# Taking the filler matmuls out of TensorE's program in a two-layer encoder trunk

**Profiler page.** How to read it: one execution, slowest core, us unless ns; L and a number is a source line. 1 busy time by engine, 2 the same in 40 slices (tenths; PEclk the granted TensorE clock), 3 DMA queues, 4 the chain that set the end, 5 groups by cost and what they waited for, 6 DMA issues and landing times.

```text
span 1760.0 us, 29249 instructions
## 1 busy us (share of the span) xinstructions
PE 1726.7 (98%) x10676; PEld 1526.7 (87%) x10676; DVE 1420.3 (81%) x1701; ACT 1220.3 (69%) x1521; POOL 46.7 (3%) x71
## 2 busy tenths in 40 slices
PE   7999999999999999999999999999999999999997
PEld 7989999999998999978888888888888888788886
DVE  5888865454558897689899899899899898898996
ACT  5587654444447865477778878877778787887784
POOL 1120000000002100000000000000000000000000
PEclk9999999999899999999999999999999999999998
DMA  9455554556354444379999999999999999999993
GB/s 317 154 156 161 170 179 147 180 173 194 115 168 147 152 151 155 109 275 372 353 338 374 342 343 384 334 352 373 343 346 365 339 359 369 333 370 346 337 380 143
DMA packets 206382, 470.59 MB, mean 267 GB/s; under 512 B 8048, under 2 KB 12448, under 8 KB 206304
## 3 DMA queue, kind: packets, MB, share of 16 engines
q1 hardware_dynamic: 203504, 462.89, 74.4%
q0 software_dynamic: 2688, 6.54, 1.6%
q10 hardware_dynamic: 112, 0.08, 0.0%
HBM read 468.42 MB, written 1.06 MB: 267 GB/s over the span
## 4 chain that ended last, share of the span: by engine, by line
PE 93%; DVE 3%; issue 2%; ACT 2%; DMA 0%; ACTq 0%; SPq 0%; DVEq 0%
PE bank L1240 28%; PE bank L1242 27%; PE bank L1241 27%; PE bank L1507 1%; DVE wlo L798 1%; PE bank L1495 1%; PE bank L1364 1%; PE bank L1317 1%; PE bank L1395 1%; ACT whi L695 1%; PE bank L1380 1%; PE bank L1333 1%; PE bank L1325 1%; PE bank L1533 1%; PE bank L1534 0%
## 5 line engine op out<-in xcount | busy, mean ns | idle before, releaser
L798 DVE TENSOR_TENSOR wlo<-raw,whi 128x1024 fp32r<-128x1024 f32 x878 | 1037.3, 1221 | 225.1 <-ACT whi L498 150.8
L695 ACT ACTIVATE whi<-raw 128x1024 fp32r<-128x1024 f32 x672 | 695.7, 1061 | 130.9 <-PE bank L1242 130.9
L1240 PE MATMUL bank<-whi,act 128*128 128x512 f32 x1344 | 531.1, 395 | 9.4 <-DVE wlo L798 7.6
L1242 PE MATMUL bank<-whi,act 128*128 128x512 f32 x1344 | 523.8, 390 | 0.0
L1241 PE MATMUL bank<-wlo,act 128*128 128x512 f32 x1344 | 523.8, 390 | 0.0
L1240 PE MATMUL bank<-hhi,whi 128*128 128x256 f32 x1200 | 344.7, 287 | 0.9 <-DVE wlo L798 0.4
L1241 PE MATMUL bank<-hlo,whi 128*128 128x256 f32 x1200 | 340.0, 283 | 0.0
L1242 PE MATMUL bank<-hhi,wlo 128*128 128x256 f32 x1200 | 340.0, 283 | 0.0
L1240 PEld LDWEIGHTS bank<-whi,act 128*128 128x128 f32 x1344 | 252.4, 188 | 67.3 <-DVE wlo L798 15.4
L498 ACT ACTIVATE whi<-raw 128x1024 fp32r<-128x1024 f32 x206 | 215.0, 1057 | 129.9 <-PE bank L1242 129.9
L1242 PEld LDWEIGHTS bank<-whi,act 128*128 128x128 f32 x1344 | 252.3, 188 | 53.5
(11 more groups left out here) (184 smaller groups left out, 1315.9 us busy)
## 6 DMA issues: line engine op xcount, KB each, us to landing
raw<-in_moe_w SPq DMA_DIRECT2D x336, 1024.0 KB, 7.2
raw<-in_w_in SPq DMA_DIRECT2D x50, 1024.0 KB, 5.1
raw<-in_ffn_w SPq DMA_DIRECT2D x33, 1024.0 KB, 5.1
raw<-in_w_o SPq DMA_DIRECT2D x8, 1024.0 KB, 5.1
raw<-in_wb_w_out SPq DMA_DIRECT2D x4, 1024.0 KB, 5.3
raw<-in_na_w_out SPq DMA_DIRECT2D x4, 1024.0 KB, 5.3
raw<-in_conv_w_out SPq DMA_DIRECT2D x4, 1024.0 KB, 5.5
bias<-bias_scratch POOLq DMA_DIRECT2D x16, 192.0 KB, 4.4
```

Of the source, the lines that this page charges most:

```text
L695: sc.activation(whi[:, s * PIECE:(s + 1) * PIECE], raw[:, r:r + PIECE], ACT.Copy).then_inc(hi_ready, 1)
L798: dv.tensor_tensor(wlo[:, w], raw[:, r:r + PIECE], whi[:, w].bitcast(F32), ALU.subtract).then_inc(lo_ready, 1)
L1240: pe.matmul(out, ahi, bhi, start=first, stop=False, skip_group_check=True)
L1242: return pe.matmul(out, alo, bhi, start=False, stop=last, skip_group_check=True)
```

**Old kernel.**

- time, median of 3: 1759.74 us (1758.15 to 1760.1)
- profiled execution, its span: 1760.0 us
- TensorE busy: 1726.7 us, 98% of the span
- VectorE, ScalarE busy: 1420.3 us (81%), 1220.3 us (69%)
- chain that ended last: PE 93%, DVE 3%, issue 2%, ACT 2%
- DMA: 470.59 MB, mean 267 GB/s
- filler matmuls: 98, in 196 records

**Computes.**

```python
for layer in range(2):
    h = rmsnorm(x, attn_norm_g[layer])
    z = h @ w_in[layer]                                   # 1024 -> 6400
    za, zbq, zbk, zbv, zc, zg = split(z)
    y_a = conv_mixer(za, ...)                             # GLU, depthwise conv of 31, LayerNorm, silu, 512 -> 1024
    y_b = window_attention(zbq, zbk, zbv, ...) @ wb_w_out[layer]
    y_c = neighbourhood_attention(zc, ...) @ na_w_out[layer]
    g = sigmoid(zg + gate_b[layer])
    x = x + (g[0] * y_a + g[1] * y_b + g[2] * y_c) @ w_o[layer]
    hf = rmsnorm(x, ffn_norm_g[layer])
    if layer == 0:
        x = x + swiglu(hf, ffn_w1, ffn_w3, ffn_w2)        # width 2816
    else:
        x = x + moe_swiglu(hf, ...)                       # top 2 of 8 experts, width 3584
```

**Patch.** Every `warm` step is taken out of the lists of both layers, the two direct calls in the router stage are taken out, and the helper goes with them. No other instruction and no wait is changed.

```diff
-    norm = lambda n: do("roots", n) + do("warm", 3) + do("spread", n) + do("warm", 9) + do("norm", n)
+    norm = lambda n: do("roots", n) + do("spread", n) + do("norm", n)
...
-        first = do("warm", 6) + [x for h in "01" for kind in ("square", "sumsq") for x in do(kind + h, "rms1")]
+        first = [x for h in "01" for kind in ("square", "sumsq") for x in do(kind + h, "rms1")]
...
-            + do("warm", 8) + nxt(0) + blk("ck", *do("sums", "cqs"), *do("roots", "cqs"), *apply(0))
+            + nxt(0) + blk("ck", *do("sums", "cqs"), *do("roots", "cqs"), *apply(0))
...
-            + do("square1", "rms2") + do("warm", 6) + do("sumsq1", "rms2") + norm("rms2"))
+            + do("square1", "rms2") + do("sumsq1", "rms2") + norm("rms2"))
...
-            def keep_warm(n, b):
-
-                for _ in range(n):
-                    pe.matmul(b[:, 0:P], ones, ident, start=True, stop=True)
...
-                    idle_bank = bank[0] if l and (1, "g") not in started else bank[7]
...
-                    elif kind == "warm":
-                        keep_warm(name, idle_bank)
...
-            keep_warm(10, bank[7])
...
-            keep_warm(6, bank[6])
```

**Forecast.** The prediction took TensorE, busy 98% of the span with 93% on its chain, to bound the kernel. Half-clock losses at the start, norms and router, less small savings, summed to about +10 us: 1769.5 us, range 1764 to 1776.

**After the run.** New time over old: 1.0053, so slower.

Without the fillers the kernel takes 1769.02 us, the median of six executions from 1765.78 to 1773.36, against 1759.66 us (1758.15 to 1762.16) before: a ratio of 1.0053, 95% interval 1.004 to 1.0067, or 9.4 us more. The profiled execution took 1767.09 us with a span of 1765.3 us, so it is one of the quicker of the six. Its span is 5.3 us longer than the one of before, and the profiles can place only these 5.3 us. The other part of the difference lies in the trace of before: in every run that has both on record, the time is 1.8 us above the span, so the profiled execution of before, with its span of 1760.0 us, took some 1761.8 us (an estimate from that), about 2 us above the median of its kernel.

What follows compares the result with a forecast made beforehand.

Steps and rivals of the forecast that it cites:

- That the fillers cost next to nothing: All filler places: about 22 us of TensorE, nearly all where it would wait for the norm chain, so removal saves little directly.
- the eight fillers before the first turn of layer 0: Eight warm matmuls of layer 0: taking them out saves about 0.8 us directly (-0.8 in the sum).
- The eight fillers before the first turn of layer 1: Layer 1's warm eight: +0.3 us, as a 2.4 us gap may rarely drop the clock.
- The norms: All four norms reach their projection, or the router, at half clock for 3.5 to 4 us: 1.8 us lost each.
- the earlier start: Kernel start: an earlier chain takes 0.5 us off the +1.8 us of the slow projection.
- the FFN norm of layer 0: Norm before layer 0's FFN: +1.8 us for the slow projection and +0.7 us for slow sums and spreads.
- The first norm of layer 1: Norm of layer 1: +1.9 us, less 0.9 for the earlier start, and +0.5 for sums that slow down sooner.
- The router: Router stage: slow thin matmuls, spread, transposes and gather, less a mask saving, forecast together at +5.6 us.
- The thin matmuls of the logits: Router stage: 32 thin matmuls of 3.78 us go to about 6.0 us (+2.2).
- The gather: End of the router stage: its 48 matmuls of 0.055 us double (+2.6 us).
- the terms ahead of it: Router before the gather: thin matmuls +2.2, spread and transposes +0.9, mask -0.6 us.
- The way to the other side: Clock holds through the 7 us gaps, only held-back starts are saved: about 1757.5 us; no separate chance given.

**Why the prediction was right, and where its sum was off.**

**The main cause: the fillers stood in waits and kept TensorE's clock up.** Without them the kernel takes 1769.02 us instead of 1759.66 us, although TensorE is busy 15.1 us less. Up to 1750 us the granted clock stood at half for 41 us in the trace without fillers and for 17 us in the one with them (summed from the windows; behind that both traces have 11 us more). At the start of the kernel and at the three norms after it TensorE waits and does thin work for several microseconds, and without fillers it runs at half clock when the work goes on (the granted clock behind the second and third norm is 0.50, 1.2 GHz), and one float32 product of three 256-column matmuls then takes 0.64 us instead of 0.36 us. That the density of the fillers does it, and not their place in the queue, is shown by one run: with all 98 fillers left where they were but cut from 128 columns to one, the kernel took 1779.43 us against 1761.05 us, with the clock at 0.50 for 31 us on end in the router stage while TensorE's records were full.

The Trainium skill's page "TensorE: Matmul & The Clock Gate", Part 1, "What's actually happening", says that the gated half rate is the default and that activity releases it. The traces agree in direction: 0.50 behind the waits, 1.00 again some us into the projection. They differ from its wording, by which the clock follows how busy the engine is: in the kernel with one-column fillers, TensorE's records were busy in 4.00 of 4.00 us from 756 to 760 us, at 0.50. By the measurement thin matmuls filled the records there and did not bring the clock back.

**That the fillers cost next to nothing: right.** The prediction said that nearly all fillers stand where TensorE would wait anyway. In front of the first FFN matmul 2.17 us of fillers and 0.44 us of waiting for `hlo` became 2.45 us of waiting. The one place that was said to gain, the eight fillers before the first turn of layer 0, gave 0.8 us between the two traces, as forecast: the kernel without fillers is 1.5 us late before it (a split on ScalarE starts at 25.82 us, before at 24.36 us) and 0.7 us late at that turn (80.85 us, before 80.18 us). But the 0.8 us is no cost of the fillers in every execution. In the trace of before, TensorE had just lost 1.5 us at half clock (71.5 to 75 us) and came late to these eight; with the same eight in place and only the router's fillers out, the turn still waited 0.48 us behind them and started at 79.61 us. The figure for all fillers together was too low, 22 us where their rows add up to 29.2 us, and the 18 records in front of the FFN are nine fillers; no term of the sum hung on either.

**The eight fillers before the first turn of layer 1, forecast at +0.3 us because the clock would rarely drop in a wait of 2.4 us: too low.** They were out in three of the profiled kernels. In two of these the clock dropped at that turn and cost 1.6 us each time (with only the router's fillers kept, and with only those behind each spread kept); in the kernel without fillers it dropped just ahead of the wait and cost nothing. The one of layer 0, out in the same three, cost 1.5 us in one of them.

**The norms, forecast at 1.8 us for each slow projection: right in mechanism, near in size in the profiled execution.** At the kernel's start the first projection is slow for 4.0 us (18.01 to 22.0 us), and from there to behind it the run goes from 0.3 us early to 1.5 us late, a loss of 1.8 us, as in the sum; the earlier start gave 0.3 us of the 0.5 us that were forecast. At the FFN norm of layer 0 the projection is slow for 3.5 us and loses 1.5 us; slow spreads add 0.4 us, together 1.9 us where 2.5 us were forecast. The forecast had its one-column sums slow as well, but they still ran at full clock (16 records in 1.95 us, as before). The first norm of layer 1 with all of its layer's mixer lost 0.6 us, where the sum had 1.8 us: TensorE was slow only for 2.8 us of the projection there, and it started 0.5 us earlier relative to its sums, since no half-clock fillers held it back.

**The router, forecast at +5.6 us: the step that failed.** In the profiled execution it cost 2.0 us (from 3.3 us late at the last norm's sums to 5.3 us at the end). Two terms of the sum were too large. The thin matmuls of the logits (32 records) were to go from 3.78 to 6.0 us and took 3.96 us, because the clock was back at the end of the 16 transposes ahead of them, which were slow themselves at 3.65 us. The gather was to double over its whole length of 2.6 us, and was slow for its first 2.6 us of 3.9 us only: a loss of 1.3 us. With the fillers of this stage alone taken out the kernel took 1764.59 us against 1761.05 us, 3.5 us and not 5.6 us. There the gather was slow almost to its end and lost 2.3 us, near the forecast, but it started only 0.6 us late, where the terms ahead of it had 2.5 us: what was slow ahead of it ended in waits for VectorE.

**Why the total fits all the same.** The profiles place 5.3 us, and the terms as forecast make 10 us; the median moved by 9.4 us. The profiled execution without fillers is about 2 us quicker than its median, and that of before about 2 us slower than its own. The agreement of 10 with 9.4 is in part luck: the router was taken too high, the turn of layer 1 too low, and all terms as sizes that hold in every execution, which they don't. With only the router's fillers kept, a kernel whose matmuls are the same up to the last norm reached it 7.7 us late instead of 3.3 us, and took 1771.32 us against 1761.05 us. Of these 4.4 us, 3.0 us arose at the first turns of the two layers, where the trace without fillers lost nothing, and 1.2 us at the FFN norm, whose projection was slow for 5.6 us instead of 3.5 us. So what a place costs depends on when the clock falls and comes back, and that differs between traces with the same matmuls. The Trainium skill's page "TensorE: Matmul & The Clock Gate", in the same section, says of a kernel's start that the number of slow matmuls changes from run to run. These two traces agree, with 15 against 25 slow matmuls behind the FFN norm, and show it in the middle of a kernel. What the slower executions of the kernel without fillers (up to 1773.36 us) lost and where was not seen, as none of them was profiled.

**The way to the other side, a clock that holds through the gaps with 1757.5 us: it did not happen.** The work behind each of the four norms began at half clock.

**What the fillers do, in detail.** They need not keep the clock from falling, and don't always: with all fillers in place the clock stood at 0.50 from 468 to 477 us, at the first norm of layer 1. And the nine fillers behind the FFN norm's spread, 2.17 us long with all fillers in place, took 3.57 us in an execution with only the last norm's and the router's fillers out. With only the nine behind each spread kept, the clock fell at the norms all the same, but came back while TensorE was still in fillers, and up to the first norm of layer 1 the run was 0.1 us ahead of the kernel with all fillers. It took 1766.14 us against 1760.47 us, and of the 3.0 us that its trace shows, 1.9 us lie behind the last norm's sums. That all of its executions behave so at the norms is not shown, as only the quickest was profiled.

**What to carry to other kernels.**

Where TensorE sets the end of a kernel, look at the granted clock in the first microseconds behind each of its waits, not only at its busy share: matmuls of 128 columns into an unread bank cost next to nothing inside a wait here, and they were worth 9.4 us of 1760. They should end when the wait ends. The same fillers with one column cost twice: the clock fell all the same, and at half clock they held back what stood behind them. When a change moves the clock, a single profiled execution places only its own share of the loss, so read more than one trace, of the kernel before too, before giving a size to a place.

**What the runs showed of the hardware that was not expected.**

- A TensorE whose records are full can sit at half clock: matmuls of one and eight columns, with a spread and 24 transposes among them, filled 737 to 761 us at 0.50 in the kernel with one-column fillers, and the gather behind them was slow for another 6 us.
- At the very start of a trace the clock column isn't to be trusted. Windows of the kernel without fillers: 11 matmuls in 2 us, then 19, both at 1.00 in the column.

```profile
20.00:22.00 2.00, 2.00 (x11) 2.00 (x11) 2.00 (x5) 0.98 (x2) 2.00 (x5) 1.00 1.08 397
22.00:24.00 2.00, 2.00 (x19) 2.00 (x18) 2.00 (x3) 0.99 (x1) 0.18 (x1) 1.00 1.02 374
```

- In the kernel without fillers the clock came back between 738 and 739 us, at the end of sixteen transposes at half clock (3.65 us). In the kernel with one-column fillers the same sixteen, also in 3.65 us, were followed by half clock. Whether the transposes brought it back is not shown.
- The clock can fall with no wait ahead of it. In the kernel before, TensorE's records were full from 70 to 75 us, behind two-column sums and the first scores, and the clock stood at 0.50 from 72 to 74 us; without fillers the same happened behind the first scores of layer 1 (0.50 from 535 to 536 us).
- The same matmuls up to the last norm ended 4.4 us apart in the traces of two kernels, by where and how long TensorE stayed at half clock: 3.0 us of it at the first turns, 1.2 us at the FFN norm.
- A slow gather bf16 matmul is visible without the clock column: its record is 0.31 us long instead of 0.22 us.
